# A hybrid decoder layer on eight cores: attention transposes moved on TensorE, last tile and first tile handled in halves

## The chip, the cores and the metric

One Trainium2 chip, eight cores. Each core runs the same program on one of the eight batch elements, with no traffic between cores. The time is in device microseconds of the slowest core.

## The reference

One decoder layer on 2048 tokens of width 1024 (float32), cut to what matters here:

```
h = LN(alpha*h + 0.5*(silu(h@Wg) * (h@Wu)) @ Wo1)          # FFN 1, inner width 2816
h = LN(alpha*h + mixer(h) @ Wmix_out)                      # gated linear recurrence (4 heads, chunk scan)
                                                           # beside causal pooling, joined
q,k,v = h@Wq, mem@Wk, mem@Wv                               # 4 heads of 256, 256 memory tokens
h = LN(alpha*h + softmax(q k^T / 16) v @ Wo)               # cross attention
h = LN(alpha*h + 0.5*(silu(h@Wg2) * (h@Wu2)) @ Wo2)        # FFN 2
```

## The kernel before

The 2048 tokens are 16 tiles of 128. The stages are FFN 1 (TensorE products partly by a Strassen scheme), the mixer, the attention and FFN 2, and each stage begins while the one before is still finishing. A row tile is numbered g: 0 to 15 are the outputs of FFN 1, 16 to 31 of the mixer, 32 to 47 of the attention, 48 to 63 of FFN 2. Each g is loaded again from memory (`ln_load_sp`), gets its residual sum and its normalisation on VectorE with small steps on GpSimd, is stored (`ln_store_sp`), and for g below 48 is cast to bf16 and transposed by DMA from SyncE's queue (`ln_tr_sp`, L822), so that the next stage can use it.

**The order of the work.** Each engine's program is a merge (`weave`) of many generators. A generator yields a planned time before each piece of work, and the merge always takes the piece with the earliest one. These planned times only set the order; the waits on semaphores set when a piece runs. They come from constants: `t_tile(i)` for mixer tile i, `t_a(i)` for attention tile i, `MIX` and `ATT` offsets, F2 for the second FFN. `bank_table` gives each product one of eight PSUM banks by the same times, and a product waits (`bank_free`) until the user of its bank before it has been read. The planned times lie some 20 to 25 us before the times of the trace in the attention.

**A mixer tile** on TensorE is `sc` (scores, L1884), `pm` (state update, L1918), `o` (L1960 and L1963), `pool`, for tiles 12 to 15 `ont` (four transposes, L581), and the output product in two halves (`Mout`, L573). `o` waits for the masked scores (VectorE L1901). After `o`, ScalarE squares, GpSimd makes the scale, VectorE multiplies (L2007), `ont` transposes, ScalarE copies the result (L2024), and `Mout` reads it.

**An attention tile** is two score halves (`as(i).0`, `as(i).1`, eight matmuls each, into banks 0 and 1 for tiles below 8, 4 and 5 above), a maximum on VectorE (L2113), four exponentials on ScalarE (L2139), reciprocal (L2152), normalisation (L2160), a transpose of the 128 x 1024 probabilities, and the output product in two halves (banks 6 and 7). For tiles 0 to 7 the transpose is eight TensorE transposes into bank 3 (`et`, L581) and a copy by ScalarE (L2183). For tiles 8 to 15 it is a DMA transpose from SyncE's queue (L2196). Attention tiles are interleaved with the mixer tiles 12 to 15, and from tile 7 on with the first products of FFN 2, whose gate products use banks 0 and 1; steps 4 to 7 of them read the normalised tiles 36 to 39. All these products are chains of eight 128x128x512 matmuls made by the same helper, L573.

**The end.** FFN 2's second half ends with seven products per pair of row tiles: P1, V1, R1, V2, R2, P2, V3. The last pair holds row tiles 59 and 63 (62nd and 63rd in order, n = 62 and 63). VectorE adds the products to the rows, GpSimd adds `sg[1]` to each half, and VectorE normalises in two passes of 1024 columns, or in two halves each for the very last.

**The start.** The first four x tiles are loaded by SyncE and ScalarE queues, cast, transposed by TensorE; tiles 4 to 7 are issued by GpSimd after the first FFN weights have landed (`ffn_wi_pool` waits, and `x_load_pool` stands behind it).

## Time and profile before

| | |
|---|---|
| median of three runs | 1284.34 us (1280.40 to 1291.29) |
| the profiled execution | 1280.57 us |
| its span, slowest core (core 0) | 1279.0 us; the cores 1266.5 to 1279.0 |
| TensorE busy | 1218.8 us, 95% |
| VectorE, ScalarE, GpSimd busy | 870.1, 471.1, 288.2 us |
| mean granted TensorE clock | 0.991 to 0.996 of full |

The span is from the first to the last instruction of the slowest core. In rows of the trace PE is TensorE's matmuls, PEld its weight loads, DVE VectorE, ACT ScalarE, POOL GpSimd and SP SyncE (SPq its DMA queue); L12 is line 12 of the kernel. A busy share is an average over the whole layer; what counts for a change is which engine is short of work at its place.

### The profile page before, as it was taken

Reading aid. Unit: us, or ns where it says so; the run is one execution under the profiler, and the core shown is the slowest. Engines: PE = TensorE matmul, PEld = TensorE weight load, DVE = VectorE, ACT = ScalarE, POOL = GpSimd, SP = SyncE. Lnnn points to the kernel's source line nnn. Section 1 sums busy time; section 2 is a strip of 40 time slices with the busy share of each in tenths; the row PEclk is TensorE's granted clock in tenths of the full one; section 3 lists DMA queues with packets and bytes.
Section 4 is the critical chain, followed back from the end, with each engine's and each line's share of the span. In section 5 each row is a group of like instructions: output and inputs, shape, how many; then the busy total and the mean of one; then the engine's idle time right before and its main releaser. Section 6 shows DMA issues by size and latency. Waiting matters only on the chain.

```text
span 1279.0 us, 22473 instructions; the slowest of 8 cores (1266.5 to 1279.0 us)
## 1 busy us (share of the span) xinstructions
PE 1218.8 (95%) x6183; PEld 583.8 (46%) x6303; DVE 870.1 (68%) x1352; ACT 471.1 (37%) x981; POOL 288.2 (23%) x475
## 2 busy tenths in 40 slices
PE   5999999999999999999998989899999999999995
PEld 4444445545544444444444444344444444444442
DVE  2876655645565665588787898666676686767786
ACT  1454501145553005635363544322211234444321
POOL 2352220000000102232333442212311242000142
PEclk9999999999999999999999999999999999999998
DMA  8899999598776956344478579999985432555131
GB/s 161 133 142 155 170 209 213 124 165 145 144 142 146 212 136 158 105 125 99 125 183 218 155 181 208 178 178 175 185 142 132 112 119 67 83 91 92 67 132 66
DMA packets 124901, 184.59 MB, mean 144 GB/s; under 512 B 79472, under 2 KB 83568, under 8 KB 122224
## 3 DMA queue, kind: packets, MB, share of 16 engines
q0 software_dynamic: 25920, 89.21, 41.4%
q1 hardware_dynamic: 98576, 92.89, 26.7%
q8 instruction: 59, 0.97, 0.3%
q10 hardware_dynamic: 288, 1.05, 0.3%
q14 instruction: 58, 0.48, 0.1%
HBM read 202.45 MB, written 39.39 MB: 189 GB/s over the span
## 4 chain that ended last, share of the span: by engine, by line
PE 80%; DMA 6%; DVE 5%; issue 5%; ACT 2%; POOL 1%; SPq 0%; DVEq 0%; ACTq 0%; POOLq 0%
PE ps L573 33%; PE ps L1077 26%; PE ps L1206 12%; PE ps L1324 6%; DMA k2s<-arena 3%; DMA arena<-arena 1%; DMA arena<-wf_in 1%; DMA arena<-x 1%; DMA out<-arena 1%; DVE arena L1809 1%; PE ps L581 1%; PE ps L930 1%; DVE arena L799 1%; DVE arena L689 0%; DVE arena L729 0%
## 5 line engine op out<-in xcount | busy, mean ns | idle before, releaser
L573 PE MATMUL ps<-arena 128*128 128x512 bf16 (+2 forms) x2568 | 536.3, 363 | 17.9 <-ACT arena L2183 4.9
L573 PEld LDWEIGHTS ps<-arena 128*128 128x128 bf16 x2624 | 248.1, 98 | 290.0 <-issue 25.4
L1077 PE MATMUL ps<-arena 128*128 128x512 bf16 x1643 | 369.0, 379 | 7.6 <-ACT arena L1110 3.3
L1077 PEld LDWEIGHTS ps<-arena 128*128 128x128 bf16 x1680 | 163.4, 98 | 198.5 <-issue 9.0
L1206 PE MATMUL ps<-arena 128*128 128x512 bf16 x688 | 153.9, 379 | 0.8
L1440 POOL DMA_DIRECT2D arena<-wf_in x87 | 47.1, 542 | 398.7 <-PE ps L1077 241.0
L1324 PE MATMUL ps<-arena 128*128 128x512 bf16 (+1 forms) x616 | 133.3, 375 | 0.9 <-DVE arena L1356 0.3
L794 DVE SCALAR_TENSOR_TENSOR arena<-arena 128x1024 f32<-128x1024 f32 x63 | 80.8, 1282 | 47.4 <-POOL arena L755 47.3
L1206 PEld LDWEIGHTS ps<-arena 128*128 128x128 bf16 x704 | 68.6, 98 | 80.6 <-issue 0.5
L689 DVE SCALAR_TENSOR_TENSOR arena<-arena,ps 128x512 f32<-128x512 f32 x96 | 65.5, 682 | 56.0 <-PE ps L1206 39.8
L1324 PEld LDWEIGHTS ps<-arena 128*128 128x128 bf16 x627 | 61.1, 98 | 72.7 <-issue 1.8
L799 DVE SCALAR_TENSOR_TENSOR arena<-arena 128x1024 f32<-128x1024 f32 x63 | 81.7, 1297 | 2.6 <-DVE arena L794 2.4
L956 ACT ACTIVATE arena<-ps 128x512 f32<-128x512 f32 x44 | 26.3, 597 | 147.5 <-PE ps L573 147.4
L1031 DVE TENSOR_TENSOR arena<-arena 128x512 bf16<-128x512 bf16 x60 | 26.4, 441 | 74.3 <-PE ps L1077 53.6
L729 DVE BATCH_NORM_STATS2 arena<-arena 128x6 f32<-128x512 f32 x98 | 67.7, 691 | 12.3 <-DVE arena L689 10.1
L753 POOL TENSOR_SCALAR arena<-arena 128x1 f32<-128x1 f32 x50 | 16.0, 320 | 210.3 <-DVE arena L735 210.2
L1150 ACT ACTIVATE arena<-ps 128x512 f32<-128x512 f32 x60 | 35.8, 597 | 65.3 <-PE ps L1077 65.3
L1124 ACT ACTIVATE arena<-ps 128x512 f32<-128x512 f32 x60 | 35.8, 597 | 63.4 <-PE ps L1077 59.5
L1168 DVE TENSOR_TENSOR arena<-arena,ps 128x512 f32<-128x512 f32 x60 | 41.2, 686 | 22.9 <-PE ps L1077 22.6
L974 DVE SCALAR_TENSOR_TENSOR arena<-arena,ps 128x512 bf16<-128x512 f32 x56 | 38.5, 687 | 18.3 <-PE ps L573 13.5
L1185 DVE SCALAR_TENSOR_TENSOR arena<-arena 128x512 bf16<-128x512 f32 x60 | 43.0, 717 | 10.6 <-DVE arena L1168 10.2
L1176 DVE SCALAR_TENSOR_TENSOR arena<-arena 128x512 bf16<-128x512 f32 x60 | 41.5, 691 | 12.3 <-ACT arena L1150 11.9
(163 smaller groups left out, 1183.4 us busy)
## 6 DMA issues: line engine op xcount, KB each, us to landing
arena<-wf_in POOLq DMA_DIRECT2D x87, 512.0 KB, 7.5
resid<-arena SPq DMA_DIRECT2D x48, 512.0 KB, 5.2
arena<-resid SPq DMA_DIRECT2D x48, 512.0 KB, 4.3
arena<-wf_out POOLq DMA_DIRECT2D x44, 256.0 KB, 8.0
arena<-x SPq DMA_DIRECT2D x18, 512.0 KB, 7.6
out<-arena SPq DMA_DIRECT2D x15, 512.0 KB, 2.9
arena<-lngb POOLq DMA_DIRECT2D x12, 512.0 KB, 8.2
arena<-wmi POOLq DMA_DIRECT2D x4, 1024.0 KB, 13.3
```

Source lines behind the costliest of these rows:

```text
L573: ins = e.matmul(out, l, r, start=(i == 0), stop=(i == n - 1))
L689: e.scalar_tensor_tensor(zt[n % 4][:, cs], zt[n % 4][:, cs], ALPHA, ps(key), ALU.mult, ALU.add).then_inc(free(key), 1)
L729: e.bn_stats(moments[n % 2][:, 6 * nh:6 * nh + 6], zt[n % 4][:, nh * 512:nh * 512 + 512]).then_inc(sem("ln_mom"), 1)
L794: e.scalar_tensor_tensor(z, z, s[:, 0:1], g_by, ALU.add if n in ACT_STATS else ALU.subtract, ALU.mult).then_inc(sem("ln_cen"), 1)
L799: e.scalar_tensor_tensor(z, z, s[:, 3:4], s_by, ALU.mult, ALU.add).then_inc(sem("ln_out"), 1)
L1077: ins = e.matmul(ps(key), left[:, k, :], right[:, k, :], start=(k == 0 and name in ("sP1", "sP7")), stop=(k == 3), skip_group_check=True)
L1168: e.tensor_tensor(u2(q), u2(q), ps(key), ALU.add).then_inc(free(key), 1)
L1176: e.scalar_tensor_tensor(H[:, hslot(f, DJ[f, half] + q), TG:2 * TG], sg[0], 0.5, u4(q), ALU.mult, ALU.mult).then_inc(sem("s_h1"), 1)
L1185: e.scalar_tensor_tensor(H[:, hslot(f, DJ[f, half] + q), 0:TG], r1(q), 0.5, u2(q), ALU.mult, ALU.mult).then_inc(sem("s_h0"), 1)
L1206: ins = e.matmul(ps(key), H[:, hslot(f, j), t0:t0 + 128], wo[:, j, nh * 512:(nh + 1) * 512], start=(j == 0), stop=(j == JC - 1), skip_grou ...
L1324: ins = e.matmul(out, left[:, sm, :], right[:, m, n0:n1], start=(m == 0 and (name in ("P1", "V1", "R1") or k[0] == "ylast")), stop=(m == 1 ...
L1440: e.dma_start(out=wi[ld % 4].rearrange("p k n -> p (k n)"), in_=wf_in_d[f][ld % JC]).then_inc(sem(f"f{f}_wi{ld % 4}"), 16)
```

## The change

It has six parts, described by what they do.

- `t_et`: the TensorE transposes of attention tiles 1, 3 and 5 go between the two score halves of the next tile, where they stood behind both. Tiles 8 to 15 are now also transposed by TensorE (into bank 6, between the score halves of the next tile) and copied by ScalarE; the DMA transposes (`att_et_sp`) are gone.
- The output products of mixer tiles 12 and 15 are planned 0.3 later. By the merge, `Mout12.0` comes behind `as1.0` (and `Mout12.1` behind `as1.1` and `et0`), and `Mout15.0` behind the first gate product of FFN 2.
- `t_o`: `o12` goes behind `pm12` and `Mout11.0`.
- The output weights of FFN 2 are loaded with other planned times.
- The first two x tiles are loaded as halves by both queues, and 18 matmuls on a zeroed tile are put ahead of TensorE's work.
- The last pair: ScalarE copies P2 negated and GpSimd adds it; VectorE adds `sg[1]` to the first half; row tile n = 62 is centered by ScalarE, multiplied by GpSimd and finished by VectorE in halves around those of n = 63; the last stores are four halves. The residual loads are planned just behind the store of the tile that had the buffer.

```diff
-        return t_tile(g - 16) + MIX["out"] + 1.8 * nh
+        return t_tile(g - 16) + MIX["out"] + (0.3 if g - 16 in (12, 15) else 0.0) + 1.8 * nh
...
+def t_et(i):
+    if i in (1, 3, 5):
+        return t_a(i) + ATILE1 + 0.7
+    return t_a(i) + (ATT["etp"] if i < 8 else ATILE2 + 0.9)
+
+def t_o(i):
+    return t_y(16 + 11, 0) + 0.45 if i == 12 else t_tile(i) + MIX["o"]
...
-        if i < 8:
-            plan.append((t_a(i) + ATT["etp"], PB["pm"], ("et", i)))
+        plan.append((t_et(i), PB["pm"] if i < 8 else 6, ("et", i)))
...
-                at = max(need - 14.0, t_end(SEQ[n - 4]) + 6.3 if n >= 4 else 0.0)
+                at = max(need - 14.0, ln_at(SEQ[n - 4], "store") + 0.05 if n >= 4 else 0.0)
...
         def x_first_sp(e):
+            for tt in range(2):
+                yield -100.0 + 0.1 * tt
+                e.dma_start(out=zt[tt][:, 0:512], in_=x_d[tt * 128:(tt + 1) * 128, 0:512]).then_inc(sem(f"x_first{tt}"), 16)
+            yield -97.0
+            e.wait_ge(sem("x_first0"), 32)
+            e.dma_start(out=zt[2], in_=x_d[256:384, :]).then_inc(sem("x_first2"), 16)
...
+        def ln_last_act(e):
+            yield ln_at(SEQ[62], "std") + 0.1
+            e.wait_ge(sem("last_mean"), 1)
+            e.activation(zt[62 % 4], zt[62 % 4], AF.Identity, bias=zsum[:, 2:3]).then_inc(sem("last_cen"), 1)
+
+        def ln_last_pool(e):
+            z = zt[62 % 4]
+            for c, at in enumerate((ln_at(SEQ[62], "nrm"), ln_at(63, "std") + 0.1)):
+                yield at
+                cs = slice(512 * c, 512 * c + 512)
+                e.wait_ge(sem("last_cen"), 1)
+                e.wait_ge(sem("ln_gain3"), 16)
+                e.tensor_tensor(z[:, cs], z[:, cs], gain[:, cs], ALU.mult).then_inc(sem("last_gain"), 1)
...
+        def zeros_pe(e):
+            yield -101.0
+            e.wait_ge(sem("zeros"), 1)
+            for k in range(18):
+                ins = e.matmul(psb[7], nb[0][:, 0:128], nb[0][:, 0:512], start=True, stop=True)
+            ins.then_inc(sem("zeros_read"), 1)
...
+            yield t_prod(1, 3, "P2") + PR + 0.1
+            key = ("P2", 1, 3)
+            e.wait_ge(full(key), after(key))
+            e.wait_ge(free(("V1", 1, 3)), after(("V1", 1, 3)))
+            e.activation(sg[0], ps(key), AF.Identity, scale=-1.0).then_inc(sem("p2_neg"), 1)
...
+                    if n == 7:
+                        e.wait_ge(free(k), after(k))
+                        e.tensor_tensor(za[:, 0:512], za[:, 0:512], sg[1], ALU.add).then_inc(sem("z_a0"), 1)
...
+                    if (half, p) == (1, 3):
+                        yield t_prod(half, p, "P2") + PR + 0.8
+                        e.wait_ge(sem("z_b1"), 8)
+                        e.wait_ge(free(("V2", half, p)), after(("V2", half, p)))
+                        e.wait_ge(sem("p2_neg"), 1)
+                        e.tensor_tensor(zb[:, 512:1024], zb[:, 512:1024], sg[0], ALU.add).then_inc(sem("p2_added"), 1)
+                        continue
...
-                    yield F2 + (7.2 * j - 28.0 if j < 18 else 7.0 * j - 26.0)
+                    yield F2 + (6.8 * j - 10.0 if j < 18 else 4.0 + 6.0 * j)
...
         def att_et_pe(e):
-            for i in range(8):
-                yield t_a(i) + ATT["etp"]
+            for i in range(NT):
+                yield t_et(i)
...
         def att_et_act(e):
-            for i in range(8):
+            for i in range(NT):
...
-        def att_et_sp(e):
-            for i in range(8, NT):
-                yield t_a(i) + ATT["et"]
-                e.wait_ge(sem("a_nrm"), i + 1)
-                e.wait_ge(full(("y", 32 + i - 2, 1)), after(("y", 32 + i - 2, 1)))
-                e.dma_start_transpose(out=exps_t(i), in_=exps(i).rearrange("p a b -> p (a b)")).then_inc(sem(f"a_et{i % 2}"), 16)
```

## Rows read from the trace of the kernel before

**Rows 1.** Slices: length, busy us of PE, PEld, DVE, ACT, POOL; clock; DMA; GB/s
```profile
680.00:700.00 20.00, 16.93 (x98) 7.84 (x98) 14.44 (x22) 7.57 (x24) 6.55 (x11) 0.91 0.73 238
...
720.00:740.00 20.00, 18.08 (x116) 9.17 (x116) 18.97 (x28) 9.27 (x31) 10.17 (x11) 1.00 0.70 184
740.00:760.00 20.00, 17.20 (x108) 8.28 (x108) 19.01 (x30) 10.19 (x34) 6.75 (x12) 1.00 0.82 172
...
800.00:820.00 20.00, 15.76 (x64) 6.61 (x65) 12.86 (x21) 5.40 (x16) 4.55 (x7) 0.91 1.20 240
```

**Rows 2.** Timeline of TensorE: start, us, instructions, idle before and its releaser
```profile
684.78 0.38 PE L1960 MATMUL ps<-arena 128*128 128x128 bf16 x4 [1.69 <-DVE arena L1901]
...
695.91 1.89 PE L573 MATMUL ps<-arena 128*128 128x512 bf16 x8 [1.21 <-ACT arena L2024]
...
714.89 1.89 PE L573 MATMUL ps<-arena 128*128 128x512 bf16 x8 [1.64 <-ACT arena L2183]
...
769.55 13.76 PE L573 MATMUL ps<-arena 128*128 128x512 bf16 x62 [1.43 <-ACT arena L2024]
...
809.02 3.61 PE L573 MATMUL ps<-arena 128*128 128x512 bf16 x16 [1.09 <-DMA arena<-arena]
...
815.73 29.47 PE L573 MATMUL ps<-arena 128*128 128x512 bf16 x126 [3.10 <-DMA arena<-arena]
```

**Rows 3.** The chain that ended last, 680 to 830: start, us, what
```profile
685.73 6.16 PE ps L573 x20
...
712.80 0.46 PE ps L581 x8
...
724.99 0.68 DVE arena L689
...
751.89 0.60 DVE arena L689
...
769.55 10.74 PE ps L573 x49
...
815.73 12.42 PE ps L573 x49
```

**Rows 4.** Timeline of VectorE
```profile
691.75 0.68 DVE L2007 TENSOR_TENSOR arena<-ps,arena 128x512 bf16<-128x512 f32 x1
...
765.00 0.17 DVE L2152 RECIPROCAL arena<-arena 128x4 f32<-128x4 f32 x1
```

**Rows 5.** Timeline of ScalarE, second exponentials of tiles 0 and 7
```profile
697.23 0.47 ACT L2139 ACTIVATE arena<-ps,arena 128x256 bf16<-128x256 f32 x1
...
770.26 0.46 ACT L2139 ACTIVATE arena<-ps,arena 128x256 bf16<-128x256 f32 x1
```

**Rows 6.** Groups by line: busy us, mean ns, idle before
```profile
L2183 ACT ACTIVATE arena<-ps 128x1024 bf16<-128x1024 bf16 x8 | 8.2, 1023 | 21.6 <-PE ps L581 21.6
```

**Rows 7.** Timeline of SyncE's DMA queue, transposes of tile 9 and of normalised tile 39
```profile
801.11 3.14 SPq L2196 DMA_TRANSPOSE arena<-arena  x1
...
805.45 2.33 SPq L822 DMA_TRANSPOSE arena<-arena  x1
```

**Rows 8.** Timeline of TensorE on core 6, the fifth gate product
```profile
816.01 44.35 PE L573 MATMUL ps<-arena 128*128 128x512 bf16 x191 [9.54 <-DMA arena<-arena]
```

**Rows 9.** Timeline of TensorE, VectorE and GpSimd near the end
```profile
1254.89 9.68 PE L1324 MATMUL ps<-arena 128*128 128x512 bf16 x55 [0.29 <-DVE arena L1356]
...
1256.68 2.18 POOL L1405 TENSOR_TENSOR arena<-arena 128x512 f32<-128x512 f32 x1 [2.22 <-DVE arena L1361]
...
1265.45 1.27 DVE L794 SCALAR_TENSOR_TENSOR arena<-arena 128x1024 f32<-128x1024 f32 x1
1266.63 0.41 DVE L1392 TENSOR_TENSOR arena<-arena,ps 128x256 f32<-128x256 f32 x1
...
1273.34 0.75 DVE L790 SCALAR_TENSOR_TENSOR arena<-arena 128x512 f32<-128x512 f32 x1
```

**Rows 10.** The chain that ended last, from the start
```profile
14.60 10.12 DMA arena<-x
```

More of the change, by code:

```diff
@@ L66 @@
            on=10.842, on_tr=11.372, ont=18.405, ont_xt=15.339, pool=0.898, pool_xt=9.652, out=20.947)
-ATT = dict(etp=12.662, etx=15.0, exp=5.671, rec=6.45, norm=8.685, et=5.62, out=19.857)
+ATT = dict(etp=12.662, etx=15.0, exp=5.671, rec=6.45, norm=8.685, out=19.857)
 KV = 5.154
@@ L668, in ln_store_sp @@
                 yield ln_at(g, "store")
-                rows = slice((g % 16) * 128, (g % 16) * 128 + 128)
-                if n == 63:
-                    for c in range(2):
-                        e.wait_ge(sem("ln_out"), n + 1 + c)
-                        e.dma_start(out=out_d[rows, 512 * c:512 * c + 512], in_=zt[n % 4][:, 512 * c:512 * c + 512]).then_inc(
-                            sem(f"z_store{n % 4}"), 16)
-                    continue
+                if n == 62:
+                    for k, (m, c) in enumerate(((62, 0), (63, 0), (63, 1), (62, 1))):
+                        rows = slice((SEQ[m] % 16) * 128, (SEQ[m] % 16) * 128 + 128)
+                        e.wait_ge(sem("ln_out"), 63 + k)
+                        e.dma_start(out=out_d[rows, 512 * c:512 * c + 512], in_=zt[m % 4][:, 512 * c:512 * c + 512]).then_inc(
+                            sem(f"z_store{m % 4}"), 16)
+                    return
+                rows = slice((g % 16) * 128, (g % 16) * 128 + 128)
                 e.wait_ge(sem("ln_out"), n + 1)
@@ L735, in ln_mom_dve @@
                 e.bn_aggr(stat[n % 4][:, 0:2], moments[n % 2] if n < 63 else moments4).then_inc(sem("ln_var"), 1)
+                if n == 62:
+                    e.wait_ge(sem("ln_var"), made)
+                    e.tensor_scalar(zsum[:, 2:3], stat[n % 4][:, 0:1], -1.0, None, ALU.mult).then_inc(sem("last_mean"), 1)
         def ln_stat_pool(e):
@@ L781, in ln_norm_dve @@
                 g_by, s_by, name = norm_of(g)
+                if n == 62:
+                    yield ln_at(SEQ[63], "var") + 0.2
+                    e.wait_ge(sem("ln_rstd"), n + 1)
+                    e.wait_ge(sem("last_gain"), 1)
+                    e.wait_ge(sem("ln_shift3"), 16)
+                    e.scalar_tensor_tensor(z[:, 0:512], z[:, 0:512], s[:, 3:4], s_by[:, 0:512], ALU.mult, ALU.add).then_inc(
+                        sem("ln_out"), 1)
+                    continue
                 yield ln_at(g, "cen")
@@ L1010, in s_xsums_dve @@
                     xt_done(e, 7)
+                else:
+                    e.wait_ge(sem("zeros_read"), 1)
                 e.wait_ge(sem("s_t"), 4 * ph + 3)
@@ L1387, in pair_res_dve @@
                         continue
-                    e.wait_ge(free(("P2", half, p)), after(("P2", half, p)))
+                    e.wait_ge(sem("p2_added"), 1)
                     for c, kc in enumerate((k, ("ylast", 0))):
@@ L2127, in att_exp_act @@
                         else:
-                            if i - 2 < 8:
-                                e.wait_ge(full(("et", i - 2)), after(("et", i - 2)))
-                            else:
-                                e.wait_ge(sem(f"a_et{i % 2}"), 16 * ((i - 2) // 2 - 3))
+                            e.wait_ge(full(("et", i - 2)), after(("et", i - 2)))
                             e.wait_ge(sem("a_rec"), i - 1)
@@ L2185, in et_done @@
         def et_done(e, i):
-            if i < 8:
-                e.wait_ge(free(("et", i)), after(("et", i)))
-            else:
-                e.wait_ge(sem(f"a_et{i % 2}"), 16 * (i // 2 - 3))
-        def att_et_sp(e):
-            for i in range(8, NT):
-                yield t_a(i) + ATT["et"]
-                e.wait_ge(sem("a_nrm"), i + 1)
-                e.wait_ge(full(("y", 32 + i - 2, 1)), after(("y", 32 + i - 2, 1)))
-                e.dma_start_transpose(out=exps_t(i), in_=exps(i).rearrange("p a b -> p (a b)")).then_inc(sem(f"a_et{i % 2}"), 16)
+            e.wait_ge(free(("et", i)), after(("et", i)))
         def att_out_pe(e):
```

54 lines of the change are left out of this document (31 added, 23 removed).

## The prediction

> **What bounds the kernel now.** I read the busy time in equal slices first: TensorE is full nearly everywhere, so the change can only pay where TensorE stands idle, at a lower clock, or where the last tile is finished. Then I read TensorE's own timeline in the stretch in which the last four mixer tiles and the attention tiles are interleaved. [rows 1] show the three kinds of places. Around 690 and around 810 TensorE is short of work and the granted clock is 0.91 of full on average; between 720 and 760 it is idle for 4.7 us at a full clock, but VectorE is busy 38 of 40. [rows 2] are the single waits, and the reader should see what released each: a VectorE copy of the scores (1.69), ScalarE copies of a transposed tile (1.21, 1.64, 1.43), and DMA transposes (1.09, 3.10). The chain of waits [rows 3] says which of them count. It runs through TensorE and ScalarE up to about 724.6, then from 724.99 to 751.89 through VectorE line after line with small gaps (first and last of about 35 pieces stand in the rows), then again through TensorE. So a TensorE wait inside 725 to 752 is covered by VectorE, and taking it away gives nothing.
>
> **The values.** The median of the runs shown is 1284.34 us, the profiled execution took 1280.57 (span 1279.0, so 1.6 around it). The sum below is a difference made in the profiled execution; I lay it on the median, which is 3.8 above it. What a measurement of this kernel can tell from no change is about 1%, 13 us: the three runs shown alone spread over 11 us.
>
> **Part 1, the mixer output product of tile 12 moved behind (o12).** Today o12 (L1960) waits 1.69 us for the masked scores, with one product of eight matmuls ready behind it. After the change pm12 and the first half of mixer output 11 go first. Eight matmuls take 8 x 0.219 = 1.75 us (10.74 for 49 in the chain), which covers the wait. Behind the wait the clock was low: 20 matmuls took 6.16 us where 20 x 0.219 = 4.38 would do, so 1.78 more is to be had if the clock stays up. Against it: o12 is the start of the path to on12 (VectorE L2007, which ended at 692.43 [rows 4]), and TensorE now reaches its transposes earlier, at about 690.8 by the count of matmuls ahead. L2007 stood behind a residual of a product that now comes earlier, so the new wait lies between 0 and 1.7; I take 0.5. Sum -1.69 -1.78 +0.5 = **-3.0** (from -3.5 to 0, the last if the clock falls all the same and the new wait is whole).
>
> **Part 2, mixer output 12 behind the first score half of attention tile 1.** Today TensorE waits 1.21 us for ScalarE's copy of ont12 and then does output 12. After the change the score half goes first. But that half writes bank 0, which still holds tile 0's first half until the exponentials of heads 0 and 1 have read it, and these stand behind the same ScalarE copy and a table load. In the trace the second exponential ends at 697.70 [rows 5], and TensorE was out of work at 695.91 - 1.21 = 694.70. Less 0.3 for the scores of tile 13, TensorE would wait 2.7 instead of 1.21: **+1.5**. Bounds: -1.21 if the half isn't held, +1.5 +1.8 = +3.3 if the clock falls behind this longer wait.
>
> **Part 3, transposes of attention tiles 1, 3 and 5 between the next tile's score halves.** Today the transposes (0.46 for eight) come right before the attention output that needs their copy, and TensorE waits in three such places (1.64, 1.75 and 1.53; one row stands). After the change a score half of 1.75 lies between them, which covers a copy of 1.02 [rows 6] and its latency. The normalisation they read is done by then: the waits that were there were for the copy, not for the normalisation. But the second of the three lies under VectorE's piece of the chain, the first leads into it, where VectorE has been busy without a gap over 1 us since 708, and behind the third the transposes of tile 6, about 7 us later at 767.4, need a normalisation of 1.7 us on ScalarE that begins when VectorE has come to the reciprocal at 765.00 [rows 4]: they would wait in its place. **0**, bounds -4.9 and 0.
>
> **Part 4, mixer output 15 behind the first gate product of the second FFN.** The same as part 2: the gate product writes bank 0, held until exponential 2 of tile 7 has ended at 770.72 [rows 5], and TensorE is out of work at 769.55 - 1.43 = 768.12. It waits 2.6 instead of 1.43: **+1.2**, bounds -1.4 and +2.9.
>
> **Part 5, exponentials of tiles 8 to 15 transposed by TensorE.** This adds 8 x 0.46 = 3.7 us of TensorE in a stretch in which it is otherwise full, so all of it is on the path, and eight copies of 1.02 on ScalarE, which is busy 5.40 of 20 there [rows 1] and hides them (uncovered they would be 8.2). The copies stand behind the FFN's gate activations, which have a step of 4.4 us each. What goes: the wait of 1.09 for the transpose of tile 9, and, I think, the 3.10 behind it. That second wait is at the second FFN's fifth gate product, for the transpose of the normalised tile 39. In [rows 7] that transpose was issued at 805.45, right behind tile 9's (3.14 us on the queue) and a load and a store. What needed it began 10.3 later, and other transposes waited likewise. The transposes of tiles 8 and 9 leave the queue, and the loads of the output weights that ran beside them begin 18 us later (first at F2 - 10 instead of F2 - 28). Their waits on GpSimd's queue go with them, and what is queued behind them are the casts, which gain. The new load times end before the pair sums that read them (F2 + 130 for the last, F2 + 157 the reader). With both waits goes the clock loss: 49 matmuls took 12.42 instead of 10.74, 1.68. Sum 3.7 - 1.09 - 3.10 - 1.68 = **-2.2**. Core 6 waited 9.54 us at this place [rows 8], the others between 3.6 and 5.3 in all, so on the other end it is 3.7 - 9.5 - 1.7 = -7.5; on the upper end tile 39's transpose is as late as before and only 1.09 goes, +2.6. Core 0 is the slowest by 0.6 only, so I keep core 0's value. The bank of the new transposes is the one that the previous tile's output uses, which VectorE releases about 3 us after the product; two products of 1.75 and the score half stand between, so a wait is 0.3 at most for tile 8.
>
> On the cost of a transposing matmul the trace and a page speak differently, and the sum stands without it. The chain has 0.46 us for eight, 57 ns each, at a granted clock of 1.00 (2.4 GHz). The Trainium skill (TensorE: Matmul & The Clock Gate, Part 4: PE-mode transpose) has about 275 ns for one in a kernel and says that such work doesn't bring the clock up; an estimate by that page would be 64 x 0.275 = 17.6 us instead of 3.7. Rows here decide for 57 ns.
>
> **Part 6, the end.** Today VectorE is behind after the last product [rows 9]: the second add of P2 and the centering of row tile 62 (L794, 1.27) stand before the last adds (L1392 at 1266.63). After the change the negated product goes over ScalarE and GpSimd and the centering too. The last four products take 9.68 from 1254.89, 2.42 each, so P2 is ready near 1262.1; 0.6 for the copy and 1.3 to 2.2 for GpSimd's add (one like it took 2.18) put L1392 at 1264.3 to 1265.2, 1.4 to 2.3 earlier. GpSimd then has a gain multiplication of that length to do close to the last variance, and if it comes first it holds that up by up to 1. And a half normalisation of 0.75 now comes after L790, which was the last. Together **-0.9** (from -2.0 to +0.7).
>
> **Part 7, the start.** The x tiles come in halves over two queues, and 18 matmuls on zeros keep TensorE busy until they land. On this core the chain is DMA [rows 10]: GpSimd issues x tiles 4 to 7 only when the first FFN weights are in, near 14, and they land at 24.7. Neither is shortened; a little less traffic is left in flight then. The matmuls on zeros end before the weights are there. **-0.5** (from -2 to +1). The earliest load time of the residual tiles and the order of the two queues otherwise change nothing: by the due times no load changes place with a store.
>
> **Sum:** -3.0 +1.5 +0 +1.2 -2.2 -0.9 -0.5 = **-3.9 us**. 1284.34 - 3.9 = 1280.4, rounded to **1280**.
>
> **Rivals.**
> *A, the waits really go.* If bank 0 is free when the moved products come (the exponentials move up with everything else), parts 2 and 4 give -1.2 and -1.4 and part 3 the two waits outside VectorE's piece, -3.2; with -3.0, -2.2, -0.9 and -0.5 that is -12.4: 1272. For it: all three kinds of waits are by far the commonest in the list. Against: the ends of the exponentials in [rows 5]. Chance 0.20.
> *B, nothing, as the clock falls in new places.* Parts 2 and 4 each with the clock loss (+3.3, +2.9), part 1 only -1.2: -1.2 +3.3 +2.9 -2.2 -0.9 -0.5 = +1.4: 1286. For it: the clock fell behind waits of 1.69 and of 3.10. Against: the wait of 1.75 between 720 and 740 left it at 1.00 [rows 1]. Chance 0.18.
> *C, slower: transposes dearer than 57 ns.* If a tile's eight hold TensorE for 1.75 us, as eight product matmuls do, instead of 0.46 (each finished before the next, or all held by the bank; it decides from the first tile on whose transposes take over 1 us), part 5 is +14.0 - 5.9 = +8.1 and the sum +6.4: 1291. The page's 275 ns is the same case; by it the estimate is +10, 1294. Against: the row. Chance 0.04, the page's figure included.
> *D, the change doesn't remove the wait for tile 39*: part 5 at +2.6, sum +0.9: 1285. Chance 0.13.
> My forecast has 0.45.
>
> **Range.** The forecast's own bounds reach some 7 either side. 1280 is taken, and for 8 in 10 the range takes in A, B and D with the spread of a median of a few runs, leaving out C and the lower tail of A: **1267 to 1289**. Faster by over 1% (below 1271.5) is half of A and a little of the forecast: 0.15. Slower by over 1% (above 1297.2) is left with 0.03. The rest, 0.82, is within 1%.
>
> **What the profile after would show.** Right: no wait before L1960 near 685; a wait of 2 to 3 us at a score half behind the first group of four transposes, and one at the first gate product; the waits before the attention outputs 1, 3 and 5 gone, but VectorE still without gaps; no DMA wait at 809 to 816 and the clock at 1.00 there; 64 more transposes in a TensorE stretch of about 3.7 us more; the last VectorE instruction about 1 us nearer to the last matmul. Wrong: score halves that don't wait (then A), or a DMA wait still ahead of the fifth gate product (then D).

## The result, and the profile after

The changed kernel took 1290.66 us (median of 20 runs) where the kernel before took 1281.96 (median of 20): ratio 1.0063, interval 1.0040 to 1.0085, about 8 us slower. The forecast was 1280.0, within 1267 to 1289: wrong in sign and out of its range. Runs in which the cores of one die or of both were slowed, which happens whatever the kernel, are left out of the ratios and of the core medians below.

A second measure is used below. The time is that of the slowest of eight cores, and which core that is, and by how much, scatters from run to run. The median of the eight spans, averaged over a kernel's runs, is far steadier (standard error 0.2 to 0.6 us); I call it the **core median**. It was 1273.8 to 1274.5 for the kernel before in the four sets of comparisons further down and 1278.9 for the changed one. So some 5 of the 8 us are lost on all cores alike, and about 3 by single cores: the slowest stands 9.3 above the core median, before 5.7 to 7.2 in the four sets.

Where on the path: the profiled executions, cut at four events of TensorE's timeline, medians over the eight cores, in us. "Start" ends at the first Strassen product, "FFN 1" at the mixer's first wait for ScalarE (1.63 us, near 500), and "mixer" where the transposes of attention tile 4 wait; "attention" holds FFN 2's first half too and ends at the first product of its second half.

| | start | FFN 1 | mixer | attention | rest |
|---|---|---|---|---|---|
| before | 34.64 | 461.33 | 245.16 | 329.98 | 201.94 |
| after | 34.70 | 461.48 | 245.58 | 333.93 | 200.66 |

The attention stage of the kernel before took 327.6 to 335.6 on its eight cores, so a difference of about 1 us between two medians of this stage can be scatter wherever DMA transposes are left in it.

TensorE's timeline after, core 0 (start, us, instructions, idle before and its releaser). L584 is what was L573, L592 the transposes (L581), L1961 the scores, L2213 the exponentials (L2139), L2234 the normalisation (L2160), L2257 the copy of a transposed tile (L2183), L2101 the copy of ont (L2024), L704 the residual (L689).

```profile
680.97 5.34 PE L584 MATMUL ps<-arena 128*128 128x512 bf16 x23
686.73 0.38 PE L592 MATMUL ps<-arena 128*128 128x128 bf16 x4 [0.42 <-DVE arena L2084]
688.01 0.22 PE L1961 MATMUL ps<-arena 128*64 128x128 bf16 x1 [0.89 <-ACT arena L2101]
...
690.63 7.01 PE L584 MATMUL ps<-arena 128*128 128x512 bf16 x24 [2.24 <-ACT arena L2213]
...
755.37 7.07 PE L584 MATMUL ps<-arena 128*128 128x512 bf16 x32 [0.89 <-ACT arena L2257]
763.70 0.83 PE L592 MATMUL ps<-arena 128*128 128x128 bf16 x12 [1.26 <-ACT arena L2234]
767.82 16.10 PE L584 MATMUL ps<-arena 128*128 128x512 bf16 x62 [3.29 <-ACT arena L2213]
...
794.07 0.61 PE L592 MATMUL ps<-arena 128*128 128x128 bf16 x8 [1.07 <-DVE arena L704]
...
804.87 0.61 PE L592 MATMUL ps<-arena 128*128 128x128 bf16 x8
805.32 13.98 PE L584 MATMUL ps<-arena 128*128 128x512 bf16 x63
```

Beside [rows 2]: the 1.69 of o12 is gone, and so are both DMA waits (1.09 and 3.10; on core 6 the 9.54 of [rows 8]). In their place stand 0.89 at the scores of mixer tile 13 and 2.24 at the first score half of attention tile 1, where 1.21 stood, and 3.29 at the first gate product, where 1.43 stood. Behind both TensorE is slow: 24 matmuls in 7.01 where 5.34 is the usual, 62 in 16.10 where 13.8 would do. The windows of core 0 show it as granted clock (columns as in [rows 1]):

```profile
680.00:700.00 20.00, 16.34 (x93) 7.71 (x93) 14.25 (x22) 8.80 (x27) 3.92 (x6) 0.91 0.93 283
760.00:780.00 20.00, 15.45 (x70) 6.82 (x69) 14.01 (x21) 7.44 (x19) 2.96 (x5) 0.83 0.82 198
800.00:820.00 20.00, 19.89 (x104) 9.51 (x105) 15.32 (x24) 8.26 (x24) 5.63 (x10) 1.00 0.77 188
940.00:952.00 12.00, 9.04 (x29) 3.38 (x28) 4.23 (x7) 0.73 (x2) 0.00 (x0) 0.72 0.85 147
```

The loss of clock at 800 to 820 has gone and one at 760 to 780 has come; that at 680 to 700 has stayed. The other cores agree: behind the 2.24 and behind the 2.90 to 3.29 the clock was low on all eight, whereas in the kernel before it fell near 685 on five of the eight and near 765 on none. A fourth place is new: at 940 this core waits for input weights, which it did not before. Core 6, the slowest, waits too (3.80), and besides has lost 9 us in FFN 1, which the change doesn't touch: one DMA transpose there held its queue for 23.34 us, VectorE's cast (L848) waited 14.20 for it, and TensorE waited 8.99 for the residual behind that cast.

```profile
944.02 16.28 PE L584 MATMUL ps<-arena 128*128 128x512 bf16 x60 [2.91 <-DMA arena<-wf_in]
```
```profile
438.31 23.34 SPq L866 DMA_TRANSPOSE arena<-arena  x1
```
```profile
460.77 0.69 DVE L848 CAST arena<-arena 128x1024 bf16<-128x1024 f32 x1 [14.20 <-DMA arena<-arena]
```
```profile
462.21 1.87 PE L1264 MATMUL ps<-arena 128*128 128x512 bf16 x4 [8.99 <-DVE arena L704]
```

### The profile page after: what moved, and what is told of

The parts are those of the page before. It is cut to its first block, busy times and chain, and to the rows that moved or that the text cites. A ratio compares the mean times of both kernels' runs of the same rounds, so it can differ in the third digit from the quotient of the medians.

```text
span 1293.5 us, 22675 instructions; the slowest of 8 cores (1274.2 to 1293.5 us)
## 1 busy us (share of the span) xinstructions
PE 1233.5 (95%) x6263; PEld 590.4 (46%) x6385; DVE 871.0 (67%) x1354; ACT 480.4 (37%) x991; POOL 288.0 (22%) x477
## 4 chain that ended last, share of the span: by engine, by line
PE 78%; DMA 7%; DVE 5%; issue 5%; ACT 2%; POOL 1%; DVEq 0%; SPq 0%; ACTq 0%; POOLq 0%
PE ps L584 33%; PE ps L1135 28%; PE ps L1264 8%; PE ps L1382 6%; DMA arena<-arena 2%; DMA arena<-x 2%; DMA arena<-wf_in 2%; PE ps L592 1%; PE ps L986 1%; DMA resid<-arena 1%; DVE arena L704 1%; DVE arena L744 0%; DVE arena L843 0%; DVE arena L838 0%; DVE arena L1332 0%
## 5 line engine op out<-in xcount | busy, mean ns | idle before, releaser
L584 PE MATMUL ps<-arena 128*128 128x512 bf16 (+2 forms) x2567 | 540.5, 364 | 18.8 <-ACT arena L2213 5.5
L584 PEld LDWEIGHTS ps<-arena 128*128 128x128 bf16 x2624 | 248.5, 98 | 291.4 <-issue 30.7
L838 DVE SCALAR_TENSOR_TENSOR arena<-arena 128x1024 f32<-128x1024 f32 x62 | 79.5, 1283 | 47.7 <-POOL arena L773 47.5
L704 DVE SCALAR_TENSOR_TENSOR arena<-arena,ps 128x512 f32<-128x512 f32 x96 | 65.5, 682 | 60.6 <-PE ps L1264 38.3
L843 DVE SCALAR_TENSOR_TENSOR arena<-arena 128x1024 f32<-128x1024 f32 x62 | 79.8, 1286 | 2.6 <-DVE arena L838 2.4
L1012 ACT ACTIVATE arena<-ps 128x512 f32<-128x512 f32 x44 | 26.3, 597 | 130.6 <-PE ps L584 130.5
L1208 ACT ACTIVATE arena<-ps 128x512 f32<-128x512 f32 x60 | 35.8, 597 | 65.6 <-PE ps L1135 65.6
L1182 ACT ACTIVATE arena<-ps 128x512 f32<-128x512 f32 x60 | 35.8, 597 | 61.7 <-PE ps L1135 61.7
L1030 DVE SCALAR_TENSOR_TENSOR arena<-arena,ps 128x512 bf16<-128x512 f32 x56 | 38.4, 687 | 18.3 <-PE ps L584 14.6
L1243 DVE SCALAR_TENSOR_TENSOR arena<-arena 128x512 bf16<-128x512 f32 x60 | 43.0, 717 | 10.2 <-DVE arena L1226 10.2
L1831 ACT ACTIVATE arena<-ps 128x512 f32<-128x512 f32 x16 | 9.6, 597 | 107.7 <-PE ps L584 107.7
```

Source lines behind the costliest of these rows:

```text
L584: ins = e.matmul(out, l, r, start=(i == 0), stop=(i == n - 1))
L704: e.scalar_tensor_tensor(zt[n % 4][:, cs], zt[n % 4][:, cs], ALPHA, ps(key), ALU.mult, ALU.add).then_inc(free(key), 1)
L838: e.scalar_tensor_tensor(z, z, s[:, 0:1], g_by, ALU.add if n in ACT_STATS else ALU.subtract, ALU.mult).then_inc(sem("ln_cen"), 1)
L843: e.scalar_tensor_tensor(z, z, s[:, 3:4], s_by, ALU.mult, ALU.add).then_inc(sem("ln_out"), 1)
L1030: e.scalar_tensor_tensor(H[:, hslot(f, j), tg * TG:(tg + 1) * TG], sg[s % 2], factor, ps(uk), ALU.mult, ALU.mult).then_inc(free(uk), 1)
L1243: e.scalar_tensor_tensor(H[:, hslot(f, DJ[f, half] + q), 0:TG], r1(q), 0.5, u2(q), ALU.mult, ALU.mult).then_inc(sem("s_h0"), 1)
```

## The experiments

My theory after the result: the two moved mixer outputs lose, as what goes ahead of them needs bank 0, which is still being read. Rivals: the later loads of the output weights, and the TensorE transposes. All fourteen kernels are either the kernel before with parts added or the changed one with parts undone. All carry the new planned times of the residual loads, too; in the traces of those built on the kernel before with its DMA transposes, SyncE's queue has the same 221 pieces in the same order as before, so these times add nothing there. "Ratio" is against the kernel before, with its interval; all lie within 2% of 1, and several intervals hold 1, so the core median carries most of what follows.

| kernel | ratio | core median | attention stage |
|---|---|---|---|
| e1, before + both outputs moved | 1.0059 (1.0022 to 1.0097) | 1279.4 | 332.58 |
| e2, after, outputs at their old place | 1.0016 (0.9989 to 1.0043) | 1271.8 | 329.71 |
| e3, before + TensorE transposes | 0.9969 (0.9944 to 0.9995) | 1271.6 | 327.82 |
| e4, before + later output weights | 1.0019 (0.9987 to 1.0051) | 1275.1 | 331.11 |
| e5, e2 with early output weights | 0.9994 (0.9974 to 1.0014) | 1269.8 | 330.00 |
| e6, before + output 12 moved | 1.0028 (1.0009 to 1.0046) | 1276.2 | 330.70 |
| e7, before + o12 moved | 0.9992 (0.9968 to 1.0016) | 1271.9 | 330.99 |
| e8, e5 without zeros | 0.9964 (0.9950 to 0.9979) | 1269.3 | 329.29 |
| e9, before + o12, transposes, end | 0.9921 (0.9887 to 0.9955) | 1267.4 | 327.82 |
| e10, before + tiles 1, 3, 5 | 0.9996 (0.9964 to 1.0028) | 1275.0 | 331.55 |
| e11, before + output 15 moved | 1.0012 (0.9978 to 1.0046) | 1278.1 | 333.32 |
| e12, e11 with another bank | 1.0009 (0.9968 to 1.0051) | 1275.0 | 331.33 |
| e13, e9 + output 15, another bank | 0.9932 (0.9904 to 0.9960) | 1268.3 | 328.44 |
| e14, e9 + output 15, same bank | 0.9944 (0.9914 to 0.9974) | 1271.6 | 331.92 |

**e1 and e2: the two outputs.**
```diff
-MIX["out"] + 1.8 * nh
+MIX["out"] + (0.3 if g - 16 in (12, 15) else 0.0) + 1.8 * nh
```
e1 

> The kernel before, with only the two mixer outputs (tiles 12 and 15) planned 0.3 later, so that a score half and the second FFN's first gate product come ahead of them. Theory 1 (bank 0 holds both products until the exponentials have read it, and the clock falls behind the longer wait): waits of 2.2 to 3 us at the score half near 691 and of about 2.9 at the gate product near 768 instead of 1.21 and 1.43, with the clock down near 768; per core 3 to 5 us longer between the transposes of tile 4 and the second half of FFN 2 or ahead of it, ratio 1.002 to 1.004. Rival (the loss of the change is the 64 added transposes): ratio 0.999 to 1.001.

e2 (the same lines the other way) 

> The changed kernel without the 0.3 of the two mixer outputs. Theory 1: 3 to 5 us of the loss come back, ratio to the kernel before 1.000 to 1.003. Rival (the transposes, or the load times, are the loss): ratio as the changed kernel's, 1.005 to 1.008.

Alone they cost 5.6 in the core median; taken out of the changed kernel they give 7.1 back. They are the largest item, but e2 still was no faster than before: something else loses as well. One half of my theory missed in e1. The waits came (0.89 and 1.95 at output 12's place, 2.83 to 3.21 at the first gate product), but the clock stayed up behind the first on all eight cores and behind the second on six. Core 0 of e1:

```profile
692.77 5.34 PE L583 MATMUL ps<-arena 128*128 128x512 bf16 x24 [1.95 <-ACT arena L2176]
...
767.06 13.97 PE L583 MATMUL ps<-arena 128*128 128x512 bf16 x64 [2.83 <-ACT arena L2176]
```

So in e1 the outputs cost mainly by the waits. In the changed kernel, with o12 moved and so a wait of 0.42 just ahead of 0.89 and 2.24, the clock was low there on all eight cores; that goes with the dearer 7.1, though no run has o12 and the outputs alone together.

**e3 and e4: the two halves of part 5.** e3 has the first of these edits, with its planned times and bank, and e4 the second:
```diff
-for i in range(8):
+for i in range(NT):
...
-yield F2 + (7.2 * j - 28.0 if j < 18 else 7.0 * j - 26.0)
+yield F2 + (6.8 * j - 10.0 if j < 18 else 4.0 + 6.0 * j)
```
e3 

> The kernel before, with only the exponentials of tiles 8 to 15 transposed by TensorE and copied by ScalarE; output weights loaded at the old times. Prediction's part 5: no DMA wait at the fifth gate product or a short one, clock 1.00 there, 3.7 us of transposes added, sum about -2, ratio 0.998. Rival (transposes are the loss): ratio 1.002 to 1.004. If the old load times still keep tile 39's transpose late, the wait stays in part and the ratio is near 1.001.

e4 

> The kernel before, with only the output weights of FFN 2 loaded at the new times. Theory 3 (the later, denser loads make an input weight load late in the middle of FFN 2's first half, as the 3.8 us wait near 950 on the slowest core after shows, and the clock falls behind it): such waits on some cores, slowest core 2 to 5 us longer than the median core more than before, ratio 1.001 to 1.004; the wait at the fifth gate product shorter by the relief of the queues. Rival (that wait is an accident): ratio 0.996 to 1.000, by the shorter wait.

The transposes gave 2.16 in the attention stage and 2.2 in the core median, and all eight cores agree within 0.06 (327.81 to 327.87; before 327.6 to 335.6). The load times cost 1.3. Windows of core 3 of e4 and of before (the last three columns are clock, DMA share and GB/s), and e4's timelines of TensorE, VectorE and SyncE's queue:

```profile
900.00:920.00 20.00, 20.00 (x94) 9.05 (x93) 14.14 (x20) 2.98 (x5) 4.81 (x9) 1.00 1.19 131
920.00:930.00 10.00, 10.00 (x48) 4.57 (x47) 6.34 (x9) 1.79 (x3) 3.72 (x6) 1.00 1.11 181
930.00:940.00 10.00, 7.87 (x37) 3.33 (x35) 6.77 (x10) 1.19 (x2) 2.12 (x4) 1.00 1.19 210
```
```profile
900.00:920.00 20.00, 20.00 (x95) 9.08 (x93) 14.06 (x20) 2.98 (x5) 5.86 (x10) 1.00 1.01 192
920.00:930.00 10.00, 10.00 (x48) 4.54 (x47) 6.38 (x9) 1.79 (x3) 2.65 (x5) 1.00 0.73 128
930.00:940.00 10.00, 10.00 (x48) 4.51 (x46) 8.31 (x13) 1.52 (x3) 1.06 (x2) 1.00 0.67 119
```
```profile
942.10 15.66 PE L583 MATMUL ps<-arena 128*128 128x512 bf16 x64 [4.23 <-DMA arena<-wf_in]
962.79 12.41 PE L583 MATMUL ps<-arena 128*128 128x512 bf16 x48 [5.04 <-DVE arena L1004]
```
```profile
959.28 0.56 DVE L1311 TENSOR_TENSOR arena<-arena 128x768 bf16<-128x768 bf16 x1 [7.64 <-DMA arena<-arena]
```
```profile
923.29 15.73 SPq L847 DMA_TRANSPOSE arena<-arena  x1
```

With the early times the DMA engines have room again by 920 (0.73); with the later ones they are full until 940 (1.11 to 1.19), and the next input weights come late. Core 3 is the extreme case, and not by the load times alone: its second wait (5.04) stands behind VectorE, which waited 7.64 for a DMA transpose of a normalised tile, and the last of these ahead of it took 15.73 on the queue. With the old load times one core of e6 and one of e10 show the same chain (waits for weights of up to 2.86 and of 8.86, then 4.89 and 2.99). Counted over all profiles, a wait of over 1 us for input weights occurs on 9 of 24 cores in the three kernels with the new load times, on 3 of 56 in the seven with the old times and DMA transposes, and on none of 48 in the six with the old times and TensorE transposes.

**e5 to e8.** e5 undoes outputs and load times in the changed kernel. e6 has only tile 12 in the tuple of e1's edit. e7 has `t_o`:
```diff
-plan.append((b + MIX["o"], PB["o"], ("o", i)))
+plan.append((t_o(i), PB["o"], ("o", i)))
```
e8 takes the zeros out of e5:
```diff
-weave(zeros_pe(e), x_tr_pe(e), ffn_first_pe(e),
+weave(x_tr_pe(e), ffn_first_pe(e),
```

e5 

> The changed kernel with two parts undone: the mixer outputs of tiles 12 and 15 back at their old places, and the output weights of the second FFN loaded as early as before. Everything else stays: o12 moved, transposes of tiles 1, 3, 5 between score halves, tiles 8 to 15 transposed by TensorE, the ends, the zeros. Theory (the whole loss is the two moved outputs, and the later weight loads cost some cores up to 9 us when the input weights fall behind them): ratio 0.995 (0.992 to 0.998), no core waits more than 1 us for an input weight between 930 and 970, attention with the first half of the second FFN at 327.5 to 328.5 on every core, mixer stage 242.5. Rival (the late input weights are chance, whatever the load times): one or more cores again with a wait of over 1.5 us there, ratio about 1.001 as with the outputs alone undone.

e6 

> The kernel before with one edit: mixer output 12 alone 0.3 us later, behind the first score half of attention tile 1; output 15 stays. The two together lost 1.15 in the mixer stage and 2.6 in the attention stage by the core medians. Theory (the score half waits for the exponentials of bank 0 and the clock falls behind it): mixer stage 246.3 (+1.1), attention stage 330.0 as before, ratio 1.001 to 1.003. Rival (tile 12 shifts what comes later too, as the scores and exponentials of all attention tiles are issued behind it): attention stage also up by over 1 us, ratio 1.004 to 1.006.

e7 

> The kernel before with one edit: the mixer output product of tile 12 behind the first half of mixer output 11. The prediction gave -3.0 for it. Theory (the wait of 1.69 and the lost clock behind it go, and little is late in its place): mixer stage 242.5 (-2.6), the rest as before, ratio 0.998. Rival (the transposes and output 12 wait for the masked copy instead, so the gain needs the other moves): mixer stage 244.5 to 245.2, ratio 1.000.

e8 

> As the kernel with the two outputs and the weight loads undone, and besides without the 18 matmuls on zeros at the start. Theory (they bring the clock up before the first transposes, but it falls again in the idle gaps of 12 to 24 us, so they are worth nothing): first Strassen product at 34.7 within 0.3, ratio equal to that kernel's within 0.002. Rival (they shorten the start): first product 0.5 to 1 us later here. Other rival (they cost clock afterwards): first product 0.5 or more earlier.

e5: no core waits for an input weight, which fits that the late weights follow from the load times (2.0 in the core median against e2); but the stage is 330.0 to 330.3 on five cores and 328.6 to 328.8 on three, and the ratio 0.9994, not 0.995: my theory that the two items were the whole loss fell. What tells the two kinds of core apart is the clock behind the transposes of tile 6. Cores 0 and 5 of e5:

```profile
760.27 0.83 PE L592 MATMUL ps<-arena 128*128 128x128 bf16 x12 [1.27 <-ACT arena L2234]
762.31 15.52 PE L584 MATMUL ps<-arena 128*128 128x512 bf16 x63 [1.21 <-ACT arena L2101]
```
```profile
763.09 0.83 PE L592 MATMUL ps<-arena 128*128 128x128 bf16 x12 [1.27 <-ACT arena L2234]
765.13 13.97 PE L584 MATMUL ps<-arena 128*128 128x512 bf16 x64 [1.21 <-ACT arena L2101]
```

Both have the wait of 1.27 that part 3 puts at tile 6, with the old 1.21 close behind; on five cores the clock falls there (15.5 for 63 where 13.97 do for 64). Behind the same pair it fell on three cores of e2, four of e8 and one of e10. e6: output 12 costs 2.3, of it 1.3 in the mixer and 0.7 in the attention stage, which may be scatter: between theory and rival. e7: o12 gives 2.5 in the mixer (242.69), as the theory had it; 1.9 is left at the end. Its attention stage took 1.0 more, within scatter; the waits at the fifth gate product are as long as before (median of the cores 4.5 in both), but the granted clock of the 6 us behind them was 0.51 to 0.54 on four cores, and that low on one core before. e8: the start didn't change (34.84 against 34.74). The core median is 0.5 lower without the zeros, with standard errors of 0.2 on either side, and the start stage doesn't show where. The rest of the step in the ratio lies in the slowest cores (e5: cores 1 and 7 with the accident in FFN 1 that core 6 had above).

**e9 to e12.** e9 joins the parts that gained. e10 has the first edit below. e11 is e1 with tile 15 alone, and e12 adds the second:
```diff
+    if i in (1, 3, 5):
+        return t_a(i) + ATILE1 + 0.7
...
-plan.append((t_ffn(f, half, s), s % 2, ("gate", f, half, s)))
+plan.append((t_ffn(f, half, s), 5 if (f, half, s) == (1, 0, 0) else s % 2, ("gate", f, half, s)))
```
e9 

> The kernel before with the three parts that gained by themselves or in sum: o12 moved, tiles 8 to 15 transposed by TensorE, the new end. Without the moved outputs, the later output weights, the transposes between score halves, the zeros and the halved x tiles. Theory (the parts add: -1.9, -2.2, -1.2 in the median of the eight cores): core median 1268.5 against 1273.8, ratio 0.995 to 0.996. Rival (the transposes between halves have a share in the gain of 4.5 that was measured with them): core median 1269.5 or more, ratio 0.997.

e10 

> The kernel before with one edit: the transposes of attention tiles 1, 3 and 5 between the next tile's score halves. The prediction gave 0 (from -4.9 to 0). Theory (the three waits for the copy go, and as much comes back behind VectorE and at the transposes of tile 6): attention stage 330 within 0.7, core median within 0.7 of 1273.8, ratio 1.000. Rival 1 (it costs, as the parts of the changed kernel add up only if something loses about 1): attention stage 331 or more, a new wait before the transposes of tile 6 of over 1 us. Rival 2 (it gains): attention stage 328.5 or less.

e11 

> The kernel before with one edit: mixer output 15 behind the first gate product of the second FFN. By the difference of the two kernels with both outputs and with output 12 alone it costs 3.2 in the core median. Theory: mixer stage 245.2, attention stage 332.5 (+2.5), a wait of 3.2 at the first gate product in place of 1.25 and the clock low behind it, ratio 1.003. Rival (output 15 costs only after output 12 has shifted the tiles): attention stage under 331, ratio 1.000.

e12 

> As the kernel with output 15 alone moved, and the first gate product writes bank 5, which nobody reads then, instead of bank 0, which the second exponential of tile 7 still reads. Theory (it is the held bank that makes the moved output dear): no wait above 0.5 at the first gate product, the clock at 1.00, attention stage 328.5 to 329 (-1.2), ratio 0.998 to 1.000. Rival (it is the order itself: ScalarE's copy, the gate activation or VectorE's residual that come later): the stage stays at 332 or more although the wait at the first gate product is gone, and another wait stands in its place.

e9 is the best version, below both kernels; its core median is 6.8 below the one before, more than the sum of its parts (5.4). e10: theory and rival 1 both half right. The core median rises by 0.8; the copy waits are gone from tiles 1 and 3 (VectorE's take their place) and shortened at tile 5, and the transposes of tile 6 wait instead. From the wait ahead of output 12 to the one ahead of output 15 TensorE takes 74.2 us on all eight cores of e10 and 73.4 to 73.6 in the kernel before, and the clock stayed up in between on all sixteen: the 0.8 lies in the order and its waits, not in the clock. Core 0 of e10:

```profile
727.26 1.89 PE L585 MATMUL ps<-arena 128*128 128x512 bf16 x8 [0.81 <-DVE arena L701]
...
730.49 3.71 PE L585 MATMUL ps<-arena 128*128 128x512 bf16 x16 [1.34 <-DVE arena L701]
...
751.75 7.07 PE L585 MATMUL ps<-arena 128*128 128x512 bf16 x32 [0.90 <-ACT arena L2222]
760.09 0.83 PE L593 MATMUL ps<-arena 128*128 128x128 bf16 x12 [1.27 <-ACT arena L2199]
```

e11 costs 3.9, so output 15 is dear by itself. e12, with a free bank, wins 3.1 of it back, but stays above before. Core 2 of e11, then of e12:

```profile
773.43 15.44 PE L583 MATMUL ps<-arena 128*128 128x512 bf16 x62 [3.04 <-ACT arena L2176]
...
822.26 127.93 PE L583 MATMUL ps<-arena 128*128 128x512 bf16 x575 [5.31 <-DMA arena<-arena]
```
```profile
763.78 8.58 PE L583 MATMUL ps<-arena 128*128 128x512 bf16 x39 [0.23 <-issue]
773.22 5.34 PE L583 MATMUL ps<-arena 128*128 128x512 bf16 x23 [0.86 <-DVE arena L699]
811.88 138.30 PE L583 MATMUL ps<-arena 128*128 128x512 bf16 x622 [4.96 <-DMA arena<-arena]
```

The wait of 3.04 is 0.23 and the matmuls run at full clock. The stage is 331.33, though, and not the 328.5 to 329 of the theory: 0.86 for VectorE comes in, and the wait for DMA transposes (4.96) stands behind and may swallow a gain. So the last pair.

**e13 and e14: the same with no DMA transposes behind**, e9 with the edits of e12 and of e11.

e13 

> The best kernel so far (o12 moved, tiles 8 to 15 transposed by TensorE, the new end; core median 1267.4, attention stage 327.82 on every core) with mixer output 15 behind the first gate product, and that product in the free bank 5. Theory (it is the held bank that made the moved output dear; and without the DMA transposes no wait at the fifth gate product gives the gain back): wait at the first gate product 0.3 or less in place of 1.25, perhaps 0.9 behind VectorE after it, attention stage 327.5 (-0.3) to 326.6 (-1.2), core median 1266.3 to 1267.1. Rival (the order itself costs): attention stage 328.5 or more.

e14 

> The same best kernel with mixer output 15 behind the first gate product, which writes bank 0 as in the changed kernel. In the kernel before this edit alone gave +3.3 in the attention stage, with the wait for DMA transposes behind it at the fifth gate product. Theory (the held bank gives 1.8 more wait and the low clock 1.3 more, and nothing behind takes any of it back now): attention stage 331 to 332 (+3.2 to +4.2), core median 1270.6 to 1271.6, ratio 0.995. Rival (the cost in the kernel before came with the DMA transposes, moved to a worse time): attention stage under 329.5.

Core 0 of e9, of e13 and of e14:

```profile
761.10 13.97 PE L582 MATMUL ps<-arena 128*128 128x512 bf16 x64 [1.25 <-ACT arena L2094]
...
784.41 0.61 PE L590 MATMUL ps<-arena 128*128 128x128 bf16 x8 [0.26 <-DVE arena L699]
```
```profile
762.58 8.79 PE L582 MATMUL ps<-arena 128*128 128x512 bf16 x40
772.23 5.34 PE L582 MATMUL ps<-arena 128*128 128x512 bf16 x24 [0.86 <-DVE arena L699]
...
787.72 0.61 PE L590 MATMUL ps<-arena 128*128 128x128 bf16 x8 [1.07 <-DVE arena L699]
```
```profile
762.25 15.66 PE L582 MATMUL ps<-arena 128*128 128x512 bf16 x64 [2.84 <-ACT arena L2206]
...
788.05 0.61 PE L590 MATMUL ps<-arena 128*128 128x128 bf16 x8 [1.07 <-DVE arena L699]
```

Seven cores of e14 stand at 331.6 to 331.9 (the eighth, 330.2, kept its clock) and all of e13 at 328.42 to 328.51. The held bank costs 331.92 - 328.44 = 3.5: a wait of 2.84, 15.66 - 13.97 = 1.69 of clock behind it, less the 0.86 for VectorE, which has caught up, and less about 0.2 between the pieces of e13. The order itself costs 328.44 - 327.82 = 0.6: 1.25 saved, but 0.86 and 1.07 - 0.26 = 0.81 for VectorE, and about 0.2 between the pieces. So the rival was right as well: with a free bank the move loses, too, only little, since VectorE's residual is next in line. For output 12 there is no such pair: that its wait is one for bank 0 rests on the row, which names the exponential (L2213).

## Why the prediction was wrong

| part | predicted | measured (core median unless said) |
|---|---|---|
| 1, o12 | -3.0 | -1.9 alone (e7) |
| 2, output 12 | +1.5 | +2.3 alone (e6) |
| 3, tiles 1, 3, 5 | 0 | +0.8 (e10) |
| 4, output 15 | +1.2 | +3.9 alone (e11), +4.2 in e14 |
| 2 and 4 together | +2.7 | +5.6 (e1), +7.1 in the changed kernel |
| 5, transposes | -2.2 | -2.2 (e3) |
| 5, load times | 0 | +1.3 (e4), +2.0 with part 5's transposes (e2 against e5) |
| 6, end | -0.9 | -1.3 in the last stage |
| 7, start | -0.5 | +0.5 for the zeros (e5, e8); halved x tiles not tried alone |
| sum | -3.9 | +5.0 (-1.9 +7.1 +0.8 -2.2 +2.0 -1.3 +0.5) |

The sum of the measured parts, +5.0, is the difference of the core medians (1278.9 less 1273.8 to 1274.5). The 7.1, the 2.0 and the 0.5 were found by undoing one part after the other; what is left, e8, is 4.5 below the kernel before, and the other four, each taken from elsewhere, make 4.6.

**The step that failed is the size of parts 2 and 4**, put at +2.7 where they cost 7.1: 4.4 of the 8.9 between forecast and measurement. The next largest are the load times, put at nothing (+2.0), part 1 (1.1 less gain), the start (1.0) and part 3 (0.8). In parts 2 and 4 the mechanism was named: bank 0 is held until the second exponential has run. The waits were foreseen at 2.7 and 2.6 and came out at 3.13 (0.89 + 2.24) and 3.29; for output 15 the copies of ont15 and of tile 6's transposes now stand ahead of that exponential on ScalarE, and tile 6 itself is 1.26 late. Behind them come 1.07 for VectorE, which the sum didn't have. But the fall of the clock behind the wait was left in the upper bound (+3.3, +2.9) and not put into the sum. In the changed kernel it fell both times on every core: on core 0 24 matmuls took 7.01 instead of 5.34 (1.7 us), and 62 took 16.10 instead of 13.76 (2.3 us). By e1 not every wait of this length has that price; it came with the rest of the change. Rival B had the fall of the clock in its sum. Taken at its prices, 1.7 to 1.8 us of clock each, B's sum of +1.4 still lacks the load times, part 3 and the start. My evidence against it, one wait of 1.75 that left the clock at 1.00 [rows 1], was no evidence for longer ones.

**Part 1** was right in mechanism and 0.5 too large in its own stage (-2.5). Its 1.78 for the clock was read from core 0; behind this wait (1.69 to 1.94) the clock had fallen on only five of the eight cores, and in e7 it fell there on none. In the changed kernel it is not seen at all: 0.89 and 2.24 stand close behind, and the window has the same 0.91 as before. It shows only with the outputs undone (e2: mixer 242.55).

**Part 3** named its successor correctly ("they would wait in its place": 1.26), but called it equal to the gain. The net was a loss of 0.8 at full clock (e10): VectorE's waits and tile 6's give back somewhat more than was saved. Besides, the wait at tile 6 stands close ahead of one of 1.2, and the two together let the clock fall on some cores: five of e5, 1.5 us each.

**Part 5** was right for the transposes, in sum and in terms: both waits gone on all eight cores, the clock at 1.00. That the number fits so well is in part luck: it was worked out for core 0, whose waits lay near the middle of the eight, while single cores gain from nothing to 7.8. Rival C is out: eight transposes take 805.32 - 804.87 = 0.45 us, 56 ns each. The Trainium skill (TensorE: Matmul & The Clock Gate, Part 4: PE-mode transpose) has about 275 ns; this case's rows, before and after, don't agree with it. An estimate with that page's figure has e3 slower than before by 64 x (0.275 - 0.056) - 2.2, some 12 us; it was faster. The load times were a miss of another kind: I checked that the output weights come in time for their own readers, and not what they push back. Those are the input weights, on the same GpSimd queue and DMA engines, by the count above.

**Part 6** was right in mechanism and somewhat small (-1.3): on core 0 the last VectorE instruction ended 18.3 after the start of the last group of products (1258.64), before 19.2 [rows 9]. The add of the negated product took 1.28 on GpSimd, and the last adds began 9.7 after that start, where it was 11.7.

```profile
1258.64 9.69 PE L1382 MATMUL ps<-arena 128*128 128x512 bf16 x54 [0.29 <-DVE arena L1419]
```
```profile
1266.81 1.28 POOL L1481 TENSOR_TENSOR arena<-arena 128x512 f32<-128x512 f32 x1 [4.20 <-ACT arena L1404]
```
```profile
1268.37 0.40 DVE L1462 TENSOR_TENSOR arena<-arena,ps 128x256 f32<-128x256 f32 x1
...
1276.19 0.75 DVE L835 SCALAR_TENSOR_TENSOR arena<-arena 128x512 f32<-128x512 f32 x1
```

What stays open: why the slowest core stands 9.3 above the core median in the changed kernel. It was 8.0 in e4 and 9.4 in e2, both with the later loads, and 3.9 to 5.2 in e3, e8, e9, e13 and e14; but e1, e5 and e12, with early loads, had 8.0, 8.2 and 8.0 too. The late input weights explain a part at most. Also open are how much of the 0.5 for the zeros is more than scatter, what the halved x tiles do by themselves, what makes a single DMA transpose take 13 to 23 us, and what decides whether the clock falls behind a wait.

## What to carry to other kernels

When an instruction is put ahead of a wait to cover it, ask which buffer it writes and who still reads that: a cover that must itself wait for a bank is worse than the wait, as everything behind it waits too. Where a row shows the clock falling behind a wait, the fall belongs in the sum of a new wait that is as long, at its price times how often it fell, and for that all cores must be read, not one. A load that is moved is to be checked against its neighbours on the queue and the DMA share of the stretch that it moves into, not only against its own reader.

## What the runs showed of the hardware

**The same wait costs clock on one core and none on the next.** Behind a wait of 2.83 to 3.21 at the first gate product the 64 matmuls took about 15 us or more on 15 of the 16 cores of e11 and e14, but on only two of the eight of e1; behind 1.95 at tile 1's scores the clock fell on two of eight in e6 (8.29 for 24 instead of 5.34) and on none of eight in e1. Shorter waits can do it too: behind the 1.69 to 1.94 of o12 in the kernel before it fell on five of eight. So the fall is a risk of each new wait, and the price of a part can differ by 1.5 to 3 us with that. What stands ahead of the wait differs between these kernels; whether that decides isn't shown.

**The 18 matmuls on zeros did their work, and it was lost again.** The first eight transposes took 0.61, where 16 had taken 2.03; but in the following gaps of about 1 us each (waits for VectorE and weights) the clock came down, just where it had been up before. The stretch 12 to 24 of core 0, before and then after:

```profile
12.00:24.00 12.00, 9.59 (x72) 7.17 (x70) 2.69 (x4) 0.60 (x1) 3.96 (x7) 1.00 0.81 162
```
```profile
12.00:24.00 12.00, 9.03 (x73) 6.92 (x74) 2.88 (x5) 0.60 (x1) 4.32 (x7) 0.72 0.99 175
```

All 24 cores of the changed kernel, e2 and e5, which have the zeros, lost clock there, three of the eight of e8, which is e5 without them, and one of eight in the kernel before.

**Taking the DMA transposes away made the cores equal.** The attention stage spread over 8 us between the cores of the kernel before, over less than 0.1 in e3, where nothing else was changed, and in e9.
